# Rounded q and gate weights by casting transfers, their low parts by an adding transfer

### What does this kernel compute?

```python
proj = jnp.einsum('bsd,de->bse', x, w_in)          # 1024 x 1024 by 1024 x 4096
q, k, v, g = jnp.split(proj, 4, axis=-1)
...
z = jnp.einsum('bhqd,bhkd->bhqk', qb, kb).astype(jnp.float32) * scale
past = jnp.arange(q1)[None, :] < jnp.arange(q0, q1)[:, None]
log_1mb = jnp.where(past, jax.nn.log_sigmoid(-z), 0.0)
rev_cs = lax.cumsum(log_1mb, axis=log_1mb.ndim - 1, reverse=True)
log_w = jax.nn.log_sigmoid(z) + rev_cs - log_1mb
w = jnp.where(past, jnp.exp(log_w), 0.0)
outs.append(jnp.einsum('bhqk,bhkd->bhqd', w.astype(v.dtype), vb))
...
y = jnp.einsum('bse,ed->bsd', o * jax.nn.silu(g), w_out)
return layer_norm(DEEPNORM_ALPHA * x + y, ln_g, ln_b)
```

### What was edited?

For pairs 1 to 7, no raw q and gate weights are loaded. When the projection of pair p is done, GpSimd issues two transfers that read pair p + 1's weights from HBM as f32 and write them as fp32r to `w_hi`. ScalarE waits for each, and writes the negated values of `w_hi` to `w_lo`. GpSimd then issues a second pair of transfers, which read the same weights from HBM again and add them to `w_lo`; TensorE's next projection waits for those. VectorE's subtraction for these tiles is left out. Pair 0, and the k, v and output weights, are as before.

```diff
@@ -213,6 +213,8 @@
         w_hi_done = [sem(f"w_hi_done_{n}") for n in ("qg", "k", "v")]
         w_split = [sem(f"w_split_{n}") for n in ("qg", "k", "v")]
         piece_split = sem("piece_split")
+        qg_cast = [sem(f"qg_cast{u}") for u in range(2)]
+        qg_added = [sem(f"qg_added{u}") for u in range(2)]
...
@@ -262,6 +264,8 @@
 
             if part == K_ and n < GROUP:
                 engine.wait_ge(piece_split, GROUP * (len(PIECES) - 1) + n + 1)
+            elif part == QG_ and n:
+                engine.wait_ge(qg_added[u], 16 * n)
             else:
                 engine.wait_ge(w_split[part], n - GROUP + 1 if part == K_ else len(UNITS[part]) * n + u + 1)
 
@@ -357,10 +361,8 @@
             sp.dma_start(ident[:, :], identity).then_inc(consts_loaded, 16)
             sp.dma_start(first[:, :], first_key).then_inc(consts_loaded, 16)
             load_w(GROUP, K_)
-            load_w(1, QG_)
             load_w(1, V_)
             for p in range(GROUP, PAIRS):
-                load_w(p, QG_)
                 if p > GROUP:
                     load_w(p, K_)
                 if p % GROUP and p < PAIRS - 1:
@@ -374,7 +376,7 @@
 
                 if e < 5:
                     part, u = ((QG_, 0), (QG_, 1), (K_, 0), (V_, 0), (V_, 1))[e]
-                    wait_split(sp, part, (GROUPS if part == V_ else PAIRS) - 1, u)
+                    wait_split(sp, part, {QG_: 0, K_: PAIRS - 1, V_: GROUPS - 1}[part], u)
                 else:
                     sp.wait_ge(wo_split, WO_ORDER.index(WO_PLACE[e]) + 1)
                 sp.dma_start(wo_raw(e), w_out[e]).then_inc(wo_loaded[e], 16)
@@ -621,12 +623,17 @@
                 raw, hi = (k1_raw, k1_hi) if p else (t[:, W_COLS[K_]] for t in (w_raw, w_hi))
                 copy(hi[:, PIECES[n]], raw[:, PIECES[n]]).then_inc(w_hi_done[K_], 1)
 
+            def negative_w(p, u):
+                cols = UNITS[QG_][u]
+
+                act.wait_ge(qg_cast[u], 16 * p)
+                nc.scalar.activation(w_lo[:, cols], w_hi[:, cols].bitcast(F32), ACT.Copy,
+                                     scale=-1.0).then_inc(w_hi_done[QG_], 1)
+
             def w_high(n, part, u):
 
                 act.wait_ge(w_loaded[part][u], 16 * (n + 1 - (GROUP if part == K_ else 0)))
-                if part == QG_ and n:
-                    act.wait_ge(qg_done, n)
-                elif part == K_:
+                if part == K_:
                     act.wait_ge(k_done, 2 * (n if n > GROUP else 1))
                 elif part == V_ and n:
                     act.wait_ge(v_done, V_READS * n)
@@ -739,7 +746,9 @@
             for u in range(2):
                 w_high(0, V_, u)
             for step, p, i in STEPS:
-                if step == "split_w":
+                if step == "split_w" and p and i[0] == QG_:
+                    negative_w(p, i[1])
+                elif step == "split_w":
                     w_high(p, *i)
                 elif step == "own":
                     x_high(KT)
@@ -891,7 +900,7 @@
                         dve.wait_ge(res_hi_done, 1)
                         nc.vector.scalar_tensor_tensor(res_lo, res, ALPHA, res_hi.bitcast(F32), ALU.mult,
                                                        ALU.subtract).then_inc(res_split, 1)
-                elif step == "split_w":
+                elif step == "split_w" and (p == 0 or i[0] != QG_):
                     w_low(p, *i)
                 elif step == "own":
                     x_low(KT)
@@ -962,9 +971,27 @@
             for n in range(len(PIECES)):
                 for p in range(GROUP):
                     piece_low(p, n)
+            def cast_w(p, u):
+                cols = UNITS[QG_][u]
+
+                pool.wait_ge(qg_done, p)
+                pool.dma_start(w_hi[:, cols], w_qg[p, :, u * DM:(u + 1) * DM]).then_inc(qg_cast[u], 16)
+
+            def add_w(p, u):
+                cols = UNITS[QG_][u]
+
+                pool.wait_ge(w_hi_done[QG_], 2 * p + u + 1)
+                pool.dma_start(w_lo[:, cols], w_qg[p, :, u * DM:(u + 1) * DM],
+                               accum_op=ALU.add).then_inc(qg_added[u], 16)
+
             for step, p, i in STEPS:
                 if step == "gate" and p < PAIRS - 1:
                     gate(pool, nc.gpsimd, p)
+                elif step == "qg" and i == 1 and p < PAIRS - 1:
+                    for u in range(2):
+                        cast_w(p + 1, u)
+                elif step == "split_w" and p and i[0] == QG_:
+                    add_w(p, i[1])
```

### Where does the old version spend its time?

The page is one execution under the profiler, slowest core; times in us unless marked ns, Lnnn a source line. Parts: engine busy times, 40 slices in busy tenths (PEclk is TensorE's granted clock), DMA queues, the critical chain, the costliest instruction groups (busy, mean ns, idle before and its releaser), DMA issues.

```text
span 275.4 us, 4349 instructions; the slowest of 8 cores (273.3 to 275.4 us)
## 1 busy us (share of the span) xinstructions
PE 263.9 (96%) x1728; PEld 240.1 (87%) x1728; DVE 170.3 (62%) x254; ACT 134.6 (49%) x252; POOL 26.9 (10%) x38
## 2 busy tenths in 40 slices
PE   8989999998999999999999999999999999999990
PEld 8668799997898999988889999988889998899870
DVE  0336670799788934451996914452996819479636
ACT  2564740886469404442946315442755338363520
POOL 0440000000400410002001300002003100000300
PEclk9999999999999999999999999999999999999998
DMA  5999927135605202200281204000386104002002
GB/s 88 274 318 217 334 66 279 52 105 145 236 2 152 79 0 73 82 0 2 43 291 48 79 0 122 34 2 0 96 277 245 70 2 154 0 2 76 2 0 76
DMA packets 8947, 28.39 MB, mean 103 GB/s; under 512 B 992, under 2 KB 1888, under 8 KB 8928
## 3 DMA queue, kind: packets, MB, share of 16 engines
q1 hardware_dynamic: 8928, 28.12, 33.0%
HBM read 27.59 MB, written 0.52 MB: 102 GB/s over the span
## 4 chain that ended last, share of the span: by engine, by line
PE 79%; DMA 8%; DVE 8%; SPq 2%; issue 1%; ACT 1%; DVEq 0%; ACTq 0%
PE ps L454 29%; PE ps L394 24%; PE ps L478 7%; PE ps L554 5%; PE ps L515 4%; PE ps L569 4%; DMA x_raw<-in_xT 4%; DMA w_raw<-in_w_v 4%; PE ps L531 4%; DVE w_lo L787 2%; DVE keep L834 1%; SPq L326 1%; PE ps L492 1%; SPq L342 1%; DVE x_raw L928 1%
## 5 line engine op out<-in xcount | busy, mean ns | idle before, releaser
L454 PE MATMUL ps<-w_hi,x_hi 128*128 128x256 f32 x256 | 73.0, 285 | 0.2 <-DVE k_lo L795 0.2
L454 PE MATMUL ps<-w_hi,x_lo 128*128 128x256 f32 x256 | 72.4, 283 | 0.0
L454 PE MATMUL ps<-w_lo,x_hi 128*128 128x256 f32 x256 | 72.3, 283 | 0.0
L454 PEld LDWEIGHTS ps<-w_hi,x_hi 128*128 128x128 f32 x256 | 49.0, 191 | 1.0 <-DVE k_lo L795 0.6
L454 PEld LDWEIGHTS ps<-w_lo,x_hi 128*128 128x128 f32 x256 | 49.0, 191 | 0.4
L454 PEld LDWEIGHTS ps<-w_hi,x_lo 128*128 128x128 f32 x256 | 49.0, 191 | 0.0
L394 PE MATMUL ps<-x_hi,w_hi 128*128 128x512 f32 x112 | 43.8, 401 | 1.4 <-ACT x_hi L610 1.4
L394 PE MATMUL ps<-x_lo,w_hi 128*128 128x512 f32 x112 | 42.6, 392 | 0.1
L394 PE MATMUL ps<-x_hi,w_lo 128*128 128x512 f32 x112 | 42.6, 390 | 0.0
L787 DVE TENSOR_TENSOR w_lo<-w_raw,w_hi 128x1024 fp32r<-128x1024 f32 x30 | 35.7, 1225 | 10.6 <-ACT w_hi L610 10.5
L610 ACT ACTIVATE w_hi<-w_raw 128x1024 fp32r<-128x1024 f32 (+2 forms) x37 | 36.2, 1016 | 7.8 <-DMA w_raw<-in_w_k 4.7
(11 more groups left out here) (96 smaller groups left out, 419.3 us busy)
## 6 DMA issues: line engine op xcount, KB each, us to landing
w_raw<-in_w_qg SPq DMA_DIRECT2D x16, 512.0 KB, 5.0
w_raw<-in_w_v SPq DMA_DIRECT2D x8, 512.0 KB, 7.9
w_raw<-in_w_out SPq DMA_DIRECT2D x8, 512.0 KB, 7.0
x_raw<-in_xT SPq DMA_DIRECT2D x7, 512.0 KB, 7.9
w_raw<-in_w_k SPq DMA_DIRECT2D x6, 512.0 KB, 5.1
x_raw<-in_xT SPq DMA_DIRECT2D x2, 256.0 KB, 6.8
x_raw<-in_xT_own SPq DMA_DIRECT2D x1, 512.0 KB, 9.4
x_raw<-in_ln_g SPq DMA_DIRECT2D x1, 512.0 KB, 7.3
```

The lines of the kernel that those rows point to most:

```text
L454: mm = nc.tensor.matmul(ps[:, PROJ[kt // 2 % 2], at:at + V_COLS], x, w, start=(k == 0 and product == 0), stop=(k == KT - 1 and product == 2))
```

### What were the times without the change?

| | before |
|---|---|
| time, median of 2 runs | 286.25 us (277.19 and 295.32) |
| the profiled execution's own time | 277.38 us |
| its span on the slowest core | 275.4 us (the eight cores: 273.3 to 275.4) |
| granted TensorE clock, eight cores | 0.991 to 0.997 |
| TensorE (PE) matmuls busy | 263.9 us, 96% |
| VectorE (DVE) busy | 170.3 us, 62% |
| ScalarE (ACT) busy | 134.6 us, 49% |
| GpSimd (POOL) busy | 26.9 us, 10% |
| DMA, mean | 103 GB/s, 28.39 MB |
| weight subtractions on VectorE (line 787) | 30 of 1,225 ns, 35.7 us |
| chain that ended last, by engine | PE 79%, DMA 8%, DVE 8%, rest 5% |

### What happened to the run time?

Slower: a run takes 13.4% more time than it did.

After the change the kernel takes 314.74 us (median of 11 runs), the kernel before 277.41 us (10 runs): a ratio of 1.1339, interval [1.1303, 1.1376]. It is slower by 37 us, three and a half times what was forecast, and outside the range. The medians take in some runs of both kernels that lie up to some 18 us higher; the ratio leaves those out.

What follows compares the result with a forecast made beforehand. TensorE was taken to set the time, busy 263.9 of 275.4 us. Nothing removed, 9 us of waits behind pairs 1, 2, 3 and 5, about 0.7 us each behind 4 and 6: 277.2 + 10.5 = 287.7 us, range 279 to 303.

Steps and rivals of the forecast that it cites:

- That the change removes nothing on the chain: VectorE loses 14 subtractions (17 us) and SyncE 14 plain loads, neither on TensorE's chain of matmuls: about 0 us removed.
- That ScalarE would hold back the turned tiles: After a projection ScalarE, in program order, waits for the casting transfers; the turned tile comes late and TensorE idles 2.3 us.
- That a cast lands in 5.5 and 6.5 us behind every pair: GpSimd's two casting transfers, issued one after the other, were estimated from a plain 512 KB load's 5.0 us.
- That the adding transfers have ample time: Adding transfers have from about 142 us to the next projection at 162.06 us, called ample; no cost was given.
- That pairs 1, 2, 3 and 5 have one order: Behind these pairs the turned tile follows the negated copies in pair 5's order, each with 2.3 us of TensorE idle.
- That a wait costs its own length: The sum counted TensorE's idle time only, such as 2.3 us behind pair 5, with no term for a lower clock.
- The four pairs 1, 2, 3 and 5: TensorE's idle before the third turned chunk behind these four pairs, 2.3 us at pair 5, was forecast to add 9 us.

### Why was the prediction wrong?

The main cause of the measured outcome: the weights' transfer may start only when the projection before it is done, and ScalarE, which works in order, stands still until it lands, so the turned tiles that TensorE needs next are late. With the negated copies of pairs 2 to 7 moved behind those tiles, and the adding transfers with them, all transfers kept, the kernel took 283.7 us against 276.5 us before, and TensorE's wait for turned tiles fell from 24.0 to 0.2 us; with plain instead of casting transfers at the same moments and no adding ones it took 312.6 us. The forecast named this mechanism. What it missed is the size: above all the landing behind two pairs, and with it the clock, the time of the adding transfers for pair 1 and the order behind pairs 1 and 2. Below, a cast is a transfer that writes `w_hi`, behind a pair means behind its projection, and the stretch from a pair lasts from the start of its copy of q and gate on ScalarE to that of the next pair.

- **That the change removes nothing on the chain**: right. VectorE lost 15.4 us of work. With the copies moved, the stretches from pairs 2 to 5 lasted 25.28 to 30.54 us, each within 0.01 us of before.
- **That ScalarE would hold back the turned tiles**: right in the mechanism. The forecast had TensorE wait 2.3 us for a second cast that lands 6.5 us after the projection's end; by the same sum it is 1.4 us for one that lands after 5.6 us, as behind pair 3, and 3.0 us for one after 7.2 us, as behind pair 5. The measured waits were 1.41 and 3.05 us.
- **That a cast lands in 5.5 and 6.5 us behind every pair**: this is the step that failed. It took the 5.0 us median of a plain load for all of them. Behind the other five pairs the second cast landed 5.6 to 7.2 us after the projection. Behind pairs 4 and 6 it landed 10.5 and 13.5 us after GpSimd had issued it. SyncE put three 512 KB loads on the same DMA engines within about a microsecond of it behind pair 4, and four, with four more in the next four microseconds, behind pair 6; in the 10.48 us behind pair 4 the engines moved 2.6 MB, as much as all five transfers hold. The forecast gave these two pairs 0.7 us each, for the 5.46 us of keys that stand first; they cost 7.4 and 10.3 us. With SyncE's loads held until the casts had landed, both stretches were those of before and the time was 297.9 us. The keys do cover a second cast that lands in 5 us; they don't cover one of 10 us. The loads' issue times were in the trace of the kernel before: SyncE sent k and v at 133.8 to 135.1 us, pair 4's projection ended at 134.2 us.
- **That the adding transfers have ample time**: right for pair 5, from which it was read, wrong for pair 1. Between the projections of pairs 0 and 1 lie only 13.7 us; cast, copy and add filled them and 4.6 us more. Without the adding transfers this stretch took 13.69 us, and 18.28 us with them. The forecast gave it nothing.
- **That pairs 1, 2, 3 and 5 have one order**: wrong for 1 and 2. It was read at pair 5. Behind pairs 1 and 2 q and the gate are turned first, and ScalarE and VectorE read them out ahead of the turned weights: from the landing of the second cast to the third chunk 4.5 us passed there, and 2.4 us behind pairs 3 and 5. So TensorE waited 3.3 and 3.9 us behind pairs 1 and 2, though the casts had landed 5.6 and 6.0 us after the projection, sooner than forecast. This is read from the trace; no run changed that order by itself.
- **That a wait costs its own length**: too small. TensorE ran at 0.50 of its clock after waits of 3.05 to 7.7 us, and its busy time grew by 9.0 us for the same 1,728 matmuls. That is a quarter of the loss, and no term of the sum had it.
- **The four pairs 1, 2, 3 and 5**: forecast 9 us, measured 3.6 + 5.1 + 1.6 + 4.5 = 14.8 us. TensorE's waits there were 11.7 us, and its busy time grew by 4.5 us for the same matmuls.

The sum of the terms: 17.7 us behind pairs 4 and 6, 14.8 us behind 1, 2, 3 and 5, 4.6 us behind pair 0, together 37.1 us, less 0.5 us outside the stretches: the 36.6 us by which the spans differ.

On the transfers the Trainium skill (DMA: Bandwidth & Descriptors, Anatomy of one DMA — SWDGE (gpsimd) path) fits one from GpSimd as 2.0 us and its bytes at 436 GB/s, so 3.2 us for 512 KB as an estimate. This case's casts took 4.0 us at the least, 5.4 us in the median and 13.5 us at the most, two of them in flight at a time: the measurement decides. Behind pairs 4 and 6, what the transfer met on the engines counted for more than its own size.

### What carries over to other kernels?

When a transfer is made to start at an event, look in the trace at what else is issued at that moment, and size its landing from that crowd, not from a median of loads that started early. Then ask which engine waits for it in order, and what that engine owes others meanwhile: the same transfers, landing just as late, cost 37 us with the wait ahead of TensorE's tiles and 7 us with it behind them for all pairs but the first. Read each pair's order of work in its own place, for one pair's rows don't stand for the others. Work through each stage on its own, the shortest above all, and add the lower clock after every long wait.

### What did the runs show of the hardware?

- Rounding to fp32r on the way cost nothing in landing: 5.4 us in the median for 512 KB from GpSimd, 5.3 us for plain copies at the same moments. An adding transfer landed in 6.7 us, and in 8.2 us in the kernel in which SyncE's loads fell beside it.
- TensorE's waits before the third turned chunk were 3.05 us behind pair 5 and 3.3 to 7.7 us behind pairs 1, 2, 4 and 6, and right after each its granted clock was 0.50; the spacing of matmuls of 256 columns went from 0.12 to 0.21 us. Behind pair 3 the wait was 1.41 us and the granted clock of the stretch stayed at 1.00.
- Being on a queue of their own did not bring GpSimd's two transfers through ahead of SyncE's three: behind pair 4 the second landed when the engines had moved 2.6 MB, as much as all five hold.
